# A decoder layer on eight cores: twelve loads of the weight stream issued by ScalarE on its own queue

## The chip, the cores and the metric

The kernel runs on the eight cores of one Trainium2 chip at once. Each core has its own engines: TensorE (PE), VectorE (DVE), ScalarE (ACT), GpSimd (POOL) and SyncE (SP), and 16 DMA engines that bring data from memory into the core's on-chip memory. A DMA is issued by an engine's sequencer; here SP and ACT issue them, each on a queue of its own. The metric is the device time of the slowest core in microseconds (us), lower is better.

## The reference

One decoder layer for 256 tokens of width 2048, in float32:

```
h = RMSNorm(x);  proj = h @ w_in          # one wide input projection, cut into 18 parts
NSA: compressed + selected + window attention over 8 heads, gated per head, times SiLU(nz)
DSA: indexer -> top-64 keys per query -> attention over 8 heads, times SiLU(dz)
y = sigmoid(mg_nsa) * (o_nsa @ w_up_nsa) + sigmoid(mg_dsa) * (o_dsa @ w_up_dsa)
x = x + y @ w_out
x = x + (p @ w_ple_proj) * sigmoid(RMSNorm(x) @ w_ple_gate)
```

Nearly all bytes are weights, about 147 MB for each core, each read once.

## The kernel before

A core computes 64 of the 256 tokens and half of the columns of most products. The weights come as a stream of 143 **chunks**, mostly of 1024 KB ([128 partitions, 2048 values]), in the order in which TensorE uses them. The blocks and their first chunks are small 0, iq 1, nq 9, kc 17, nz 21, mg0 29, ks 37, c1 41, c2 45, dq 49, dk 57, dz 61, kw 69, mg1 73, mg2 81, mg3 89, un0 97, ud0 101, un1 105, ud1 109, out0 113, out1 121, ple 129, ga 130, gb 138 (to 142). Chunk 129 has 1024 KB too, the eight ga chunks have 768 KB, gb has three of 512 KB and two of 256 KB.

**The ring.** Chunks go into a ring of 12 slots (`RING`), chunk c into slot c % 12. From chunk 2 to 127 two chunks travel in one load of 2048 KB (`PAIRED`; 128 rows of 16 KB), named here by its even first chunk; chunk 128 is a load of 1024 KB (rows of 8 KB) by itself. TensorE raises `chunk_used` by one after the last matmul of each chunk. The issuer of a load (c, n) waits until `chunk_used` has reached c + n - 12, that is until the slots are free, and TensorE waits on `landed[slot]` before a chunk. SP issues all of these loads, in order (lines 294 to 299), and after them three of the four stores of the output.

**TensorE** runs the blocks in order. `own` (L886) computes a chunk in two halves of the 128 output rows; in the profile a chunk of 1024 KB is 8 matmuls (x8). Between the chunks it runs small pieces by hooks: within mg1, mg2 and mg3 (24 chunks, numbered m = 0 to 23, so chunk 73 + m) it runs the attention. Head pair j (0 to 3) has four visits, after chunk m = 3 + 5j (visit 1: scores), 4 + 5j (visit 2: transposes of the probabilities), 6 + 5j (visit 3: products with V) and 7 + 5j (visit 4: transposes of the output). The gates' products at the end (ga, gb) use x2T, which is made of the results of out0 and out1; out1 ends with chunk 128.

**ScalarE** follows the same order. In a loop over m it does its part of the visits: at visit 1 the exponentials (L542, L544), at visit 2 the copies probT, prob_cT and probT (L547, L549, L550; TensorE's visit 3 waits for them), at visit 4 the copies into oT. After m = 7, 15 and 23 it does `merge_gate`. Ahead of the loop stands `keys_turned` of kw, the copy into kT. At the start of the kernel ACT issues three loads of its own: vec (53.5 KB), pT (64 KB) and w2 (256 KB), of 128 rows each, beside SP's first three, two halves of x_t (1024 KB each) and w_small (832 KB), also of 128 rows each.

Of the kernel before, what the change touches and what calls it, by code (L numbers as in the profile page):

```python
# [66 lines left out]
START, END = {}, {}  # L67
# [5 lines left out]
RING = 12  # L73
PAIRED = range(2, N_COMMON + 16, 2)
LOADS = [(c, 2 if c in PAIRED else 1) for c in range(N_CHUNKS) if c - 1 not in PAIRED]


def _landings():

    count, of = [0] * RING, {}  # L80
    for first, n in LOADS:
        count[first % RING] += 1
# [34 lines left out]
def build(nc, x_t, vec_d, p_t, w2_d, w_small, w_stream, w_gate, w_ple, out):  # L117
    ctx = ExitStack()

    def sb(name, shape, stack=None, dtype=F32):  # L120
        return (stack or ctx).enter_context(nc.sbuf_tensor(name, shape, dtype))

    def sem(name):
        return ctx.enter_context(nc.semaphore(name))

    with ctx:
        with ExitStack() as raw:
            ring = sb("ring", [P, RING, CHUNK], raw)
# [68 lines left out]
        ple = sb("ple", [P, N])  # L197
# [49 lines left out]
        landed = [sem(f"landed{s}") for s in range(RING)]  # L247
        chunk_used = sem("chunk_used")
# [22 lines left out]
        def bank_of(name, t=0):  # L271
            return (TURN[name] + t) % NACC

        sources = {0: w_small}
# [5 lines left out]
        for name, (cols, kts) in GATES.items():  # L280
            for i, n in enumerate(kts):
                size = n * 2 * (cols.stop - cols.start)
                sources[START[name] + i] = w_gate[:, at:at + size]
                at += size

        block = ctx.enter_context(nc.Block())


        @block.sync
        def _(sp):  # L290
            for c in range(2):
                sp.dma_start(hT[:, 8 * c:8 * c + 8, :], x_t[c].rearrange("p (k t) -> p k t", t=T)).then_inc(x_in[c], 16)
            for c, n in LOADS:
                if c + n > RING:

                    sp.wait_ge(chunk_used, c + n - RING)
                src, slot = sources[c], c % RING
                dst = ring[:, slot:slot + 2, :].rearrange("p c n -> p (c n)") if n == 2 else ring[:, slot, 0:src.shape[-1]]
                sp.dma_start(dst, src).then_inc(landed[slot], 16)

            for n, name, half in ((0, "ga", 0), (0, "ga", 1), (1, "gb", 0)):
                cols = GATES[name][0]
                sp.wait_ge(out_ready, n + 1)
                sp.dma_start(out[:, half * N + cols.start:half * N + cols.stop],
                             g_t[half * OWN:(half + 1) * OWN, cols]).then_inc(stored, 16)
            sp.wait_ge(stored, 64)
# [88 lines left out]
        def _(act):  # L395
# [5 lines left out]
            def turned(b, n, dst, src, scale=1.0):  # L401

                act.wait_ge(filled[b], n)
                s.activation(dst, src, ACT.Copy, scale=scale).then_inc(drained[b], 1)  # L404
# [95 lines left out]
            def merge_gate(n):  # L500
                b = bank_of(f"mg{n}")
                act.wait_ge(chunk_used, END[f"mg{n}"])
                s.activation(mg_t[n][:, :], acc[b][:, :], ACT.Tanh, scale=half_rstd_x[:, 0:1]).then_inc(acc_out[b], 1)
# [12 lines left out]
            src = aux[BO][0:NBP, :].rearrange("p (a n) -> p a n", a=2)  # L516
# [20 lines left out]
            def attend(j, visit):  # L537
                if visit == 1:

                    for br in range(3):  # L540
                        act.wait_ge(neg_ready, 2 * j + (1 if br < 2 else 2))
                        s.activation(prob[:, br, :], prob[:, br, :], ACT.Exp, bias=neg_mx[:, br:br + 1],  # L542
                                     accum_out=rowsum[:, br + 1 if br < 2 else 3:br + 2 if br < 2 else 4]).then_inc(exp_ready, 1)
                    s.activation(prob_c[:, :], prob_c[:, :], ACT.Exp, bias=neg_mx[:, 3:4],  # L544
                                 accum_out=rowsum[:, 0:1]).then_inc(exp_ready, 1)
                if visit == 2:
                    turned(BT, T_ATT + 2 * j, probT[:, 0:2, :, :], aux[BT][:, :].rearrange("p (b k n) -> p b k n", b=2, k=TT))  # L547
                    act.wait_ge(filled[BO], O_ATT + j)
                    s.activation(prob_cT[:, :], aux[BO][0:NC, T:T + P], ACT.Copy)  # L549
                    s.activation(probT[:, 2, :, :], aux[BO][:, 0:T].rearrange("p (k n) -> p k n", k=TT),  # L550
                                 ACT.Copy).then_inc(drained[BO], 1)
                if visit == 4:
                    act.wait_ge(filled[BT], T_ATT + 2 * j + 1)
                    for m in range(2):
                        e = s.activation(oT[:, m, j:HEADS:HG, :], aux[BT][:, m * P:(m + 1) * P].rearrange("p (g t) -> p g t", g=GROUPS),
                                         ACT.Copy)
                    e.then_inc(drained[BT], 1)

            for m in range(24):
                if m in VISITS:  # L560
                    attend(*VISITS[m])
                if m % 8 == 7:
                    merge_gate(1 + m // 8)

            for pr in range(2):
                turned(BT, T_Y + pr, yT[:, 8 * pr:8 * pr + 8, :].rearrange("p (h c) t -> p c h t", h=2),
                       aux[BT][:, :].rearrange("p (c h t) -> p c h t", c=4, h=2))
            b = bank_of("ple")
            act.wait_ge(chunk_used, END["ple"])
            s.activation(ple[:, :], acc[b][:, :], ACT.Copy, scale=0.5).then_inc(acc_out[b], 1)  # L570
# [2 lines left out]
            for name, (cols, _) in GATES.items():  # L573
                act.wait_ge(chunk_used, END[name])
                s.activation(g_t[:, cols], acc[bank_of(name)][:, 0:cols.stop - cols.start], ACT.Tanh, scale=half_rstd[:, 0:1]).then_inc(g_tanh, 1)
# [6 lines left out]
        def _(dve):  # L582
# [266 lines left out]
            for n, (cols, _) in enumerate(GATES.values()):  # L849
                dve.wait_ge(g_tanh, n + 1)  # L850
                v.scalar_tensor_tensor(out=g_t[:, cols], in0=g_t[:, cols], scalar=1.0, in1=ple[:, cols], op0=ALU.add,
                                       op1=ALU.mult).then_inc(g_step, 1)
                dve.wait_ge(g_step, n + 1)
                v.tensor_tensor(g_t[:, cols], g_t[:, cols], x2[:, 0, cols], ALU.add).then_inc(out_ready, 1)
# [400 lines left out]
```

## Time and profile before

| | before |
|---|---|
| time, median of 3 runs (us) | 446.5 |
| lowest to highest (us) | 444.69 to 447.24 |
| the profiled execution's own time (us) | 446.19 |
| its span, slowest core (us) | 444.4 |
| TensorE busy | 387.9 us, 87% |
| VectorE, ScalarE, GpSimd busy | 25%, 20%, 4% |
| DMA | 147.55 MB, mean 332 GB/s |

The span runs from the first to the last instruction of the slowest core; what is between it and the execution's time lies around the instructions. In the profile L299 is line 299 of the kernel. A busy share counts the time in which an engine had an instruction in work; matmuls are pipelined, so a busy TensorE is not one at its peak. "SPq" and "ACTq" are the sequencers of SP and ACT when they issue a DMA, and "PEld" is TensorE's weight load.

### The profile page before, as it was taken

The page shows a single profiled execution, that of the slowest core. Times are in us where ns is not written, and L with a number is a line of the kernel's source. Part 1 is how long each engine was busy: PE and PEld are TensorE (multiplying, and loading weights), DVE is VectorE, ACT ScalarE, POOL GpSimd, SP SyncE. Part 2 cuts the span into 40 slices and gives each one's busy share as a digit, 9 for nine tenths or more (in the row PEclk, how much of TensorE's full clock was granted, in tenths as well). Part 3 has the DMA queues.
Part 4 walks back from the last instruction along what each step waited for, and adds up shares of the span by engine and source line. Part 5 has one row for each costly group of instructions (what it writes and reads, how often), then busy time and mean ns, then how long its engine had stood idle before and what let it go on. Part 6 is the DMA issues. An engine that isn't in the chain of part 4 may idle for free.

```text
span 444.4 us, 4620 instructions; the slowest of 8 cores (442.3 to 444.4 us)
## 1 busy us (share of the span) xinstructions
PE 387.9 (87%) x1965; PEld 197.1 (44%) x1965; DVE 111.1 (25%) x231; ACT 87.3 (20%) x151; POOL 18.6 (4%) x49
## 2 busy tenths in 40 slices
PE   0599997999999999989999999999985788675965
PEld 0594332885334874237836844344421223121323
DVE  2924205554004211025214412232200101010101
ACT  2803115111122301124225222331200000000000
POOL 3001000100400001001010010000000000000010
PEclk9999888788888888889999999999998979899999
DMA  7999999999999999999999999999999999999994
GB/s 215 328 338 346 332 341 348 344 336 335 333 344 333 338 347 339 339 345 345 346 342 333 352 338 347 338 333 348 341 348 342 342 344 344 342 347 331 330 334 135
DMA packets 12581, 147.55 MB, mean 332 GB/s; under 512 B 1552, under 2 KB 1936, under 8 KB 3856
## 3 DMA queue, kind: packets, MB, share of 16 engines
q1 hardware_dynamic: 12048, 146.84, 97.1%
q10 hardware_dynamic: 512, 0.42, 0.4%
q8 instruction: 15, 0.25, 0.2%
q14 instruction: 6, 0.05, 0.0%
HBM read 146.99 MB, written 0.26 MB: 331 GB/s over the span
## 4 chain that ended last, share of the span: by engine, by line
PE 54%; DMA 34%; DVE 6%; issue 3%; ACT 3%; POOL 0%; DVEq 0%; ACTq 0%
DMA ring<-in_w_stream 27%; PE acc L886 24%; PE acc L905 7%; PE acc L907 7%; PE acc L906 7%; DMA ring<-in_w_gate 5%; PE acc L941 2%; DMA vec<-in_vec 2%; PE acc L921 2%; DVE x_own L603 1%; PE aux_s L1058 1%; ACT prob L542 1%; DVE w_lo L721 1%; ACT w_hi L426 1%; PE aux_t L956 1%
## 5 line engine op out<-in xcount | busy, mean ns | idle before, releaser
L886 PE MATMUL acc<-ring,h_own 128*64 128x512 f32 x576 | 145.0, 653 | 0.3 <-DMA ring<-in_w_stream 0.3
L886 PEld LDWEIGHTS acc<-ring,h_own 128*64 128x64 f32 x576 | 41.4, 146 | 82.2 <-issue 79.9
L905 PE MATMUL acc<-w_hi,hT_hi 128*128 128x512 f32 x128 | 54.5, 425 | 5.1 <-DVE w_lo L721 5.1
L907 PE MATMUL acc<-w_lo,hT_hi 128*128 128x512 f32 x128 | 53.8, 420 | 0.0
L906 PE MATMUL acc<-w_hi,hT_lo 128*128 128x512 f32 x128 | 53.7, 419 | 0.0
L721 DVE TENSOR_TENSOR w_lo<-ring,w_hi 128x2048 fp32r<-128x2048 f32 x16 | 36.7, 2292 | 54.9 <-ACT w_hi L426 54.9
L886 PE MATMUL acc<-ring,oT 128*64 128x512 f32 x128 | 34.4, 684 | 11.6 <-DMA ring<-in_w_stream 11.5
L886 PE MATMUL acc<-ring,yT 128*64 128x512 f32 x128 | 31.1, 627 | 13.1 <-DMA ring<-in_w_stream 13.1
L426 ACT ACTIVATE w_hi<-ring 128x2048 fp32r<-128x2048 f32 x16 | 30.6, 1914 | 54.8 <-PE acc L907 35.1
L905 PEld LDWEIGHTS acc<-w_hi,hT_hi 128*128 128x128 f32 x128 | 26.6, 208 | 14.8 <-issue 8.7
L907 PEld LDWEIGHTS acc<-w_lo,hT_hi 128*128 128x128 f32 x128 | 26.6, 208 | 5.5
L906 PEld LDWEIGHTS acc<-w_hi,hT_lo 128*128 128x128 f32 x128 | 26.6, 208 | 5.4
L941 PE MATMUL acc<-ring,hT 128*128 128x64 f32 x64 | 14.2, 423 | 16.1 <-DMA ring<-in_w_small 15.8
L886 PEld LDWEIGHTS acc<-ring,oT 128*64 128x64 f32 x128 | 9.7, 155 | 35.4 <-DMA ring<-in_w_stream 17.8
L886 PEld LDWEIGHTS acc<-ring,yT 128*64 128x64 f32 x128 | 8.9, 142 | 32.5 <-DMA ring<-in_w_stream 17.3
L941 PEld LDWEIGHTS acc<-ring,hT 128*128 128x128 f32 x64 | 13.8, 331 | 16.3 <-DMA ring<-in_w_small 15.8
L886 PE MATMUL acc<-ring,x2T 128*64 128x384 f32 (+1 forms) x128 | 16.1, 387 | 5.4 <-DMA ring<-in_w_gate 5.2
L817 DVE SCALAR_TENSOR_TENSOR mg_t<-mg_t,acc 128x512 f32<-128x512 f32 x4 | 2.7, 687 | 45.9 <-PE acc L886 45.9
L886 PEld LDWEIGHTS acc<-ring,x2T 128*64 128x64 f32 x128 | 7.5, 136 | 13.7 <-DMA ring<-in_w_gate 7.7
L404 ACT ACTIVATE yT<-aux_t 128x512 f32<-128x512 f32 x2 | 1.2, 597 | 51.6 <-PE aux_t L930 51.6
L828 DVE TENSOR_SCALAR x<-acc 128x512 f32<-128x512 f32 x2 | 1.4, 690 | 36.3 <-PE acc L886 36.3
L702 DVE TENSOR_TENSOR junk<-k_nat 128x512 f32<-128x512 f32 x3 | 2.1, 692 | 27.6 <-ACT v_nat L414 27.6
(192 smaller groups left out, 249.2 us busy)
## 6 DMA issues: line engine op xcount, KB each, us to landing
ring<-in_w_stream SPq DMA_DIRECT2D x63, 2048.0 KB, 24.8
ring<-in_w_gate SPq DMA_DIRECT2D x8, 768.0 KB, 29.0
hT<-in_x_t SPq DMA_DIRECT2D x2, 1024.0 KB, 9.2
ring<-in_w_stream SPq DMA_DIRECT2D x2, 1024.0 KB, 24.5
ring<-in_w_gate SPq DMA_DIRECT2D x3, 512.0 KB, 23.3
ring<-in_w_ple SPq DMA_DIRECT2D x1, 1024.0 KB, 33.3
ring<-in_w_small SPq DMA_DIRECT2D x1, 832.0 KB, 14.1
ring<-in_w_gate SPq DMA_DIRECT2D x2, 256.0 KB, 20.5
```

What stands on the lines that cost most here:

```text
L426: s.activation(w_hi[:, i % HI, :], ring[:, c % RING, :], ACT.Copy).then_inc(w_rounded, 1)
L542: s.activation(prob[:, br, :], prob[:, br, :], ACT.Exp, bias=neg_mx[:, br:br + 1], accum_out=rowsum[:, br + 1 if br < 2 else 3:br + 2 if b ...
L603: v.scalar_tensor_tensor(out=x_own[:, kts, :], in0=src, scalar=one, in1=x_own[:, kts, :], op0=ALU.mult, op1=ALU.add).then_inc(x_picked if ...
L721: v.tensor_tensor(w_lo[:, slot, :], ring[:, slot, :], w_hi[:, i % HI, :].bitcast(F32), ALU.subtract).then_inc(w_split, 1)
L886: e = mm.matmul(o[half * OWN:(half + 1) * OWN, 0:width], src[:, kt, :], w[:, (2 * k + half) * width:(2 * k + half + 1) * width], start=(kt ...
L905: mm.matmul(o[t][:, :], high, w_hi[:, i % HI, cols], start=(kt == 0), stop=False)
L906: mm.matmul(o[t][:, :], low, w_hi[:, i % HI, cols], start=False, stop=False)
L907: e = mm.matmul(o[t][:, :], high, w_lo[:, slot, cols], start=False, stop=(kt == KD - 1))
L921: e = mm.matmul(o[tile * NBP:(tile + 1) * NBP, 0:HID], xf[:, kv, pos, :], w[:, k * HID:(k + 1) * HID], start=(pos < 4), stop=(pos >= CLEN ...
L941: mm.matmul(o[:, t * ID:(t + 1) * ID], hT[:, kt, t * P:(t + 1) * P], w[:, kt * SMALL:kt * SMALL + ID], start=(kt == 0), stop=(kt == KD - 1))
L956: e = mm.matmul(aux[BT][:, 0:T], ones[:, :], sq_sum[:, c, :], start=(c == 0), stop=(c == 3))
L1058: e = mm.matmul(aux[b][half * OWN:(half + 1) * OWN, out_cols], stationary[:, half * OWN:(half + 1) * OWN], moving[half], start=starts[0], ...
```

## The change

From chunk 84 on every second load goes to ACT: 84, 88, 92, ... 124 (2048 KB each) and 128 (1024 KB), twelve in all. SP passes over these and goes on with 86, 90, ..., 126, and all from 129 on. Waits, sources, slots and semaphores of the loads are the same as before. In ACT's program a load stands behind ACT's part of the steps m = 0, 4, 8, 12, 16 and 20, three behind the loop (108, 112, 116), two between the two copies into yT (120, 124) and one (128) behind them.

```diff
+ACT_FIRST, ACT_STEP = 84, 4
+BY_ACT = {c: n for c, n in LOADS if c in range(ACT_FIRST, START["ple"], ACT_STEP)}
...
+        def ring_slots(c, n):
+            slot = c % RING
+            return ring[:, slot:slot + 2, :].rearrange("p c n -> p (c n)") if n == 2 else ring[:, slot, 0:sources[c].shape[-1]]
...
             for c, n in LOADS:
+                if c in BY_ACT:
+                    continue
                 if c + n > RING:
 
                     sp.wait_ge(chunk_used, c + n - RING)
-                src, slot = sources[c], c % RING
-                dst = ring[:, slot:slot + 2, :].rearrange("p c n -> p (c n)") if n == 2 else ring[:, slot, 0:src.shape[-1]]
-                sp.dma_start(dst, src).then_inc(landed[slot], 16)
+                sp.dma_start(ring_slots(c, n), sources[c]).then_inc(landed[c % RING], 16)
...
+            def loads(first, last):
+
+                for c in range(first, last + 1, ACT_STEP):
+                    act.wait_ge(chunk_used, c + BY_ACT[c] - RING)
+                    act.dma_start(ring_slots(c, BY_ACT[c]), sources[c]).then_inc(landed[c % RING], 16)
+
             for m in range(24):
                 if m in VISITS:
                     attend(*VISITS[m])
                 if m % 8 == 7:
                     merge_gate(1 + m // 8)
+                if m % ACT_STEP == 0:
+                    loads(ACT_FIRST + m, ACT_FIRST + m)
+            loads(ACT_FIRST + 24, ACT_FIRST + 32)
 
             for pr in range(2):
+                if pr:
+                    loads(ACT_FIRST + 36, ACT_FIRST + 40)
                 turned(BT, T_Y + pr, yT[:, 8 * pr:8 * pr + 8, :].rearrange("p (h c) t -> p c h t", h=2),
                        aux[BT][:, :].rearrange("p (c h t) -> p c h t", c=4, h=2))
+            loads(ACT_FIRST + 44, ACT_FIRST + 44)
```

## Rows read from the trace of the kernel before

**Rows 1.** The cores: median span and granted clock of each die.
```profile
die 0 (median of its cores): 443.6 us, clock 0.913
die 1 (median of its cores): 443.8 us, clock 0.913
```
**Rows 2.** The page: DMA in 40 slices; queues with packets, MB, share.
```profile
DMA  7999999999999999999999999999999999999994
...
q1 hardware_dynamic: 12048, 146.84, 97.1%
```
**Rows 3.** The waits of SP's queue: us in total, times, longest.
```profile
SPq L299 <- PE acc L886: 284.5, 60, 32.6
```
**Rows 4.** Line 299: issues with duration in ns (min/median/max), and to landing.
```profile
L299 SPq DMA_DIRECT2D ring<-in_w_stream x65: 327/328/1204, 2.1 to 381.3; - x65
L299 SPq DMA_DIRECT2D ring<-in_w_gate x13: 327/635/4178, 389.2 to 420.1; - x13
...
DMA to landing us min/median/max: 10.7/24.9/44.7
```
**Rows 5.** Line 299 again, two single loads: 82, then 128.
```profile
L299 SPq DMA_DIRECT2D ring<-in_w_stream x1: 328/328/328, 253.9 to 253.9; - x1
...
DMA to landing us min/median/max: 19.5/19.5/19.5
...
L299 SPq DMA_DIRECT2D ring<-in_w_stream x1: 328/328/328, 381.3 to 381.3; - x1
...
DMA to landing us min/median/max: 31.9/31.9/31.9
```
**Rows 6.** The chain that ended last: start us, us, what (load 126, load 140).
```profile
377.51 32.98 DMA ring<-in_w_stream
...
415.94 22.86 DMA ring<-in_w_gate
...
438.85 1.99 PE acc L886 x32
```
**Rows 7.** TensorE in order of time: start us, us, what (idle before).
```profile
282.29 1.92 PE L886 MATMUL acc<-ring,h_own 128*64 128x512 f32 x8
...
289.02 1.48 PE L1058 MATMUL aux_s<-v_nat,probT 128*64 128x128 f32 x24
...
304.67 1.94 PE L886 MATMUL acc<-ring,h_own 128*64 128x512 f32 x8
...
335.47 3.65 PE L886 MATMUL acc<-ring,oT 128*64 128x512 f32 x16 [2.60 <-DMA ring<-in_w_stream]
341.47 5.23 PE L886 MATMUL acc<-ring,oT 128*64 128x512 f32 x16 [2.35 <-DMA ring<-in_w_stream]
```
**Rows 8.** ScalarE in order of time: start us, us, what.
```profile
265.42 0.69 ACT L404 ACTIVATE kT<-aux_t,k_gain 128x512 f32<-128x512 f32 x1 [4.41 <-PE aux_t L930]
...
285.81 0.36 ACT L550 ACTIVATE probT<-aux_o 128x256 f32<-128x256 f32 x1
...
441.91 0.54 ACTq L578 DMA_DIRECT2D out_cols<-g_t  x1
```
**Rows 9.** DMA issues by line: KB each, us from issue to landing.
```profile
ring<-in_w_small SPq DMA_DIRECT2D x1, 832.0 KB, 14.1
w<-in_w ACTq DMA_DIRECT2D x1, 256.0 KB, 14.3
...
vec<-in_vec ACTq DMA_DIRECT2D x1, 53.5 KB, 7.7
```
**Rows 10.** Stretches: us, busy of each engine, PEclk, DMA share, GB/s.
```profile
12.00:16.00 4.00, 0.22 (x1) 0.22 (x2) 3.86 (x7) 3.91 (x8) 0.00 (x0) 1.00 1.00 323
270.00:410.00 140.00, 115.08 (x626) 42.62 (x624) 19.32 (x75) 16.03 (x55) 0.00 (x0) 0.95 1.00 342
301.00:322.00 21.00, 20.81 (x147) 9.21 (x145) 5.22 (x24) 4.54 (x16) 0.00 (x0) 1.00 1.01 347
```
**Rows 11.** The stretch in which the gates are computed, same columns.
```profile
417.00:437.00 20.00, 14.80 (x89) 5.63 (x87) 1.06 (x3) 1.11 (x3) 1.16 (x4) 1.00 0.97 321
```

## The prediction, made before the changed kernel ran

> **What bounds the kernel now.** I read the cores first: the two dies lie 0.2 us apart at the same granted clock, so the slowest core can stand for all [rows 1]. The page comes next. The 16 DMA engines are busy in nine tenths or more of 38 of the 40 slices, and SP's queue alone, which carries the weights, fills 97.1% of their time [rows 2]. Which of the two bounds the end is told by the waits. SP waits 284.5 us for TensorE to give ring slots back, so it is never late by its own doing [rows 3]. Such a wait looks like a bound of TensorE, but each load lands 24.9 us (median) after its issue [rows 4]. That is how a full queue looks. Load 82 lands at 253.9 + 19.5 = 273.4 us [rows 5] and load 126 at 377.5 + 33.0 = 410.5 us [rows 6], with 22 loads of 2.10 MB from the one to the other: 6.23 us for each. So 19.5 us of waiting is three loads and 33 us is five. The DMA engines always have something queued.
>
> In the chain of waits these loads come again and again, as whole waits of 33.0 us and 22.9 us [rows 6]. In the blocks behind the attention TensorE is idle before its matmuls because of the stream, 2.60 and 2.35 us in two of them. Two chunks (one load) cost TensorE 3.65 us against the 6.23 us that bring them [rows 7]. So **the span is the bytes of the stream over its rate, plus a tail**: load 140 lands at 438.8 us, the last 32 matmuls end at 440.8 [rows 6], and the last store is issued at 441.9 us [rows 8]. A change helps if it raises the rate or shortens that tail; it hurts if it lowers the rate, lets the queues run dry, or makes TensorE late by more than it can win back before the last load.
>
> **Step 1, the issues.** Eleven loads of 2 MB and one of 1 MB (84, 88, ... 128) go from SP to ACT. On SP an issue takes 0.33 us at the median [rows 4], so SP loses 12 x 0.33 = 3.9 us. It was waiting anyway, so the gain is nothing. On ACT an issue took 0.54 us at the end of the kernel [rows 8]. The twelve cost ACT 4.0 to 6.5 us. Five stand in the attention (m = 0, 4, 8, 12, 16), a sixth at m = 20, and six behind it, where ACT sits idle. The tightest place is m = 8: ACT comes to it when the exponentials of head pair 1 are done, issues, and only then copies probT, prob_cT and probT, of which the last ended at 286.2 us. What waits for the copies is visit 3 on TensorE at 289.02 us [rows 8, 7]. Cover 2.8 us against 0.54. The longest issue of a stream load on SP was 1.2 us, in the first burst [rows 4], and would be covered too. SP's gate issues reach 4.18 us with about ten loads outstanding on its queue; ACT never has more than three, so I leave that price out of the sum. Path: 0.
>
> The queues it is moved past: on ACT, load 84 stands behind kT, which is done at 266.1 us [rows 8]; its gate, chunk 73, is the first of the attention and passed some us before. Load 92 stands behind the exponentials of head pair 1 in the same way. SP in turn issues 86, 90, ... no longer behind ACT's loads. With three loads in the queues a few us of delay leave none empty: 0.
>
> **Step 2, the order of landing.** This is the real change. The trace has a place where both queues are full: the start. ACT's first load, vec (53.5 KB, 128 rows), lands 7.7 us after its issue, and its third, w2 (256 KB, 128 rows), 14.3 us; SP's third, w_small (832 KB, 128 rows), 14.1 us [rows 9]. The third issues of both stand at about 1.7 us, so the two land together, though SP's queue had moved 2.9 MB by then and ACT's 0.4. Were the queues served by bytes or in order of issue, vec would have landed far sooner. They are served row by row in turn, whatever the size of a row. Hence, with 16 KB rows on both, each queue gets half the rate as soon as ACT has a load in it.
>
> At 266.1 us SP's queue holds about 1 us of load 80 (273.4 - 6.2 = 267.2), then 82 and 86; ACT's 84 is served beside them. Load 84 lands at 266.1 + 2 x 6.23 = 278.6 us, where it was due at 273.4 + 6.2 = 279.6. Load 82 needs 1.18 loads of SP's queue at half rate: 266.1 + 2 x 1.18 x 6.23 = 280.8 us, 7.4 us later than before. Its matmuls started at 282.29 us [rows 7], so 1.5 us of its margin of 8.9 are left. From there SP's loads land every 12.5 us (86 at 293, 90 at 306, 94 at 318, 98 at 331 us), each with one of ACT's some 2 us ahead of it. The first to be late is 90, whose matmuls started at 304.67 us [rows 7]: about 1 us. From 306 us TensorE waits for every second load and then works four chunks at once (7.3 us of 12.5). It runs up to 6 us later than before; the DMA engines do as much as before, since at every moment at least one queue holds a load. A later TensorE issues later by up to 6 us, against 24.9 to 33 us of queue. Middle: 0.
>
> **Step 3, the end.** What counts is when out1 is done, as the gates' matmuls need x2T. Loads 126 and 128 share the engines, and SP's next loads stand behind 126, so nothing that is not needed is served first: 126 lands when all bytes up to 128 are there, at 381.3 + 31.9 = 413.2 us, where 128 landed before [rows 5]. Then three chunks at 1.83 us end out1 at 418.7 us, where it was 415.9 (the issue that it releases) [rows 6]: **+2.8 us**. The longer pauses may also drop the clock once more. A pair of chunks that ran partly at the lower level took 5.23 instead of 3.65 us, and over the whole stretch from 270 to 410 us 0.95 was granted [rows 7, 10]: **+1.6 us**, so 4.4 in all. Cover: from 417 to 437 us TensorE is busy 14.8 of 20 us [rows 11], so it can win back **5.2 us** while the gates land on their old schedule (they are all SP's, in order, behind the same bytes). 2.8 or 4.4 are both under it. The last landings stay, and the tail behind them too.
>
> **Sum** against the profiled execution (446.2 us, its span 444.4 and 1.8 around it): 0 + 0 + 0 = 446.2 us. It lies 0.3 us under the median of the three runs, 446.5, which I give as the forecast. About 0.5%, 2.2 us, is what a measurement of this kernel can tell from no change.
>
> What the change surely frees is SP's issue time, 0.33 us a load, and SP spends 284.5 us in waits [rows 3, 4]. The Trainium skill (DMA: Bandwidth & Descriptors, "Issuing engines are not separate DMA queues") speaks against any gain too: loads issued from several engines run on the same 16 DMA engines, and only issue time is saved. By it the sum is the same 446.2 us, and on the issues the trace agrees.
>
> **The rivals.**
> *Alternating costs rate (slower).* With ACT's third small load in the queue, from 12 to 16 us, the engines moved 323 GB/s, against 347 in the best long stretch [rows 10]. That is 4 x 24/347 = 0.28 us for 128 / 16 = 8 rows of ACT on each engine, 0.035 us a turn. ACT's 12 loads have 96 such turns: **+3.3 us, 449.5**. For it: two streams at once are seen nowhere else. Against it: the small rows themselves explain a lower rate. If all 147 us from 266 to 413 ran at 323 instead of 342 GB/s it would be +8.6 us, 454.8. It decides from 2.2 us on.
> *ACT's queue falls behind (slower).* If 128 is served after ple and ga.0 (1024 + 768 KB, 5.4 us at 342 GB/s), it lands at 418.6 and out1 ends at 420.4, 4.5 us late; with a drop of the clock 6.1, which is 0.9 over the cover, and with a second 2.5: **447.1 to 448.7**. Against it: at 266 us ACT starts with an empty queue and SP with 2.2 loads, so ACT is ahead.
> *Two queues raise the rate (faster).* The best long stretch has 347 GB/s, the mean of 270 to 410 us is 342 [rows 10]. At 347 over 147 us it is -2.1 us: **444.1**. For it: 21 us at that rate occur with one queue. Against it: the engines are busy 1.00 of the time with one queue [rows 10], so there is no gap to fill.
> The Trainium skill (the same page, "Bandwidth") puts what a core gets from its memory at about 358 GB/s; an estimate from it would be 147 x (1 - 342/358) = -6.6 us. No long stretch here shows such a rate.
>
> **Numbers.** Forecast 0.62, alternating costs rate 0.19, ACT's queue behind 0.07, higher rate 0.12. The range goes from 443.5 (the faster case and a little) to 451.5 us (above 449.5, not the far bound). Of the first rival's share a little stays within 0.5%, and of the forecast's a little falls outside on either side: faster 0.12, same 0.63, slower 0.25. The likeliest case's own range is 445 to 448 us.
>
> **What would show it.** Right: ACT's queue has 12 loads more, its attention rows are unmoved but for 0.5 us; loads 84 and 82 land within 3 us of each other near 280 us; waits of TensorE on the stream begin near 306 us and come in half as many, twice as long; out1 ends 3 to 4.5 us later; GB/s as before; the last load lands near 440 us. Wrong: a rate under 335 GB/s between 270 and 410 us, DMA share under 0.97 there, ACT issues of several us, or no wait of TensorE between ga.4 and gb.2.

## The result: 449.1 us, 0.6% slower than before

The changed kernel takes 449.14 us (median of nine executions, 447.95 to 449.69), the kernel before on the same chip 446.5 us. The ratio is 1.0063, with a 95% interval of 1.0046 to 1.0079. A ratio compares only executions in which neither die lags at a lower clock, so it can differ a little from that of the medians. The forecast of 446.5 us named the wrong case: a loss of 0.6% is more than the 0.5% that was forecast as "no change", and the interval leaves no room for 1.000. The time itself lies inside the range. The profiled execution took 449.14 us as well, its slowest core, core 1, 447.3 us.

First the cores, which answer to [rows 1]:

```profile
core 1: 447.3 us, clock 0.879
...
core 5: 441.3 us, clock 0.926
...
die 0 (median of its cores): 445.5 us, clock 0.896
die 1 (median of its cores): 444.2 us, clock 0.924
```

The cores no longer agree: core 5 is 6 us faster than core 1. So the loss does not come to every core alike. The page, in 40 slices of 11.2 us and by queue, against [rows 2]:

```profile
DMA  7999999999999999999999997999999999999995
GB/s 216 332 343 336 344 340 336 344 333 349 340 347 327 340 347 349 341 343 346 347 344 340 350 334 233 315 329 330 346 346 330 347 344 338 343 341 341 322 338 181
...
q1 hardware_dynamic: 10320, 122.72, 80.8%
q10 hardware_dynamic: 2240, 24.53, 16.3%
```

The second queue carries what it was meant to: 24.1 MB less on SP's (146.84 - 122.72), and a sixth of the engines' time on ACT's. But the digit of slice 25 (268 to 280 us) is a 7, and 233 GB/s is moved there. The three slices behind it have 315 to 330. The kernel before has a 9 throughout [rows 2]. Stretches of core 1 show the place (columns as in [rows 10]):

```profile
0.00:236.00 236.00, 209.11 (x1005) 120.97 (x1007) 74.44 (x129) 59.20 (x80) 16.31 (x43) 0.88 0.99 336
...
236.00:259.00 23.00, 23.00 (x92) 16.63 (x89) 9.77 (x5) 7.19 (x6) 0.00 (x0) 0.87 1.00 342
262.00:282.00 20.00, 19.80 (x120) 9.22 (x120) 4.27 (x17) 5.22 (x16) 1.20 (x2) 0.97 0.83 277
...
269.00:271.00 2.00, 2.00 (x12) 0.75 (x10) 0.69 (x1) 0.28 (x1) 0.19 (x1) 1.00 0.17 74
271.00:273.00 2.00, 2.00 (x16) 0.89 (x14) 0.00 (x0) 0.41 (x1) 0.00 (x0) 1.00 0.44 131
...
282.00:312.00 30.00, 29.88 (x190) 12.95 (x188) 7.51 (x38) 8.16 (x28) 0.00 (x0) 0.91 0.99 323
312.00:410.00 98.00, 80.51 (x367) 27.52 (x365) 10.76 (x33) 5.78 (x18) 0.00 (x0) 0.84 1.00 342
...
417.00:437.00 20.00, 19.32 (x92) 6.99 (x88) 2.08 (x4) 0.77 (x2) 1.15 (x4) 0.86 1.00 330
```

The same core of the kernel before:

```profile
0.00:236.00 236.00, 216.38 (x1017) 122.53 (x1019) 75.98 (x130) 59.62 (x80) 16.27 (x43) 0.86 0.99 333
...
236.00:259.00 23.00, 23.00 (x102) 18.07 (x98) 8.09 (x5) 6.91 (x5) 0.00 (x0) 1.00 0.99 341
262.00:282.00 20.00, 19.79 (x129) 8.52 (x127) 4.92 (x23) 4.68 (x15) 1.20 (x2) 1.00 0.99 339
282.00:312.00 30.00, 29.56 (x201) 12.76 (x198) 9.20 (x49) 8.79 (x32) 0.00 (x0) 1.00 1.00 341
312.00:410.00 98.00, 72.50 (x349) 24.27 (x351) 8.07 (x17) 4.02 (x12) 0.00 (x0) 0.95 1.00 342
```

For four microseconds the DMA engines were short of work: busy 0.17 of the time in the first two and 0.44 in the next. On all eight cores of this profile kw ran at 0.84 to 0.87, and six of them have a share of 0.77 to 0.96 from 262 to 282 us. On core 1 the loss in bytes is 20 x (339 - 277) / 342 = 3.6 us, and the 30 us behind it lose 30 x (341 - 323) / 342 = 1.6 us more; from 312 us on the rates are equal. That is 5.2 us, and core 1 ends 3.2 us after its span before (444.1). The other 2 us lie ahead of the changed loads: up to 236 us this execution had already moved 236 x (336 - 333) = 0.7 MB more, which is 2.1 us.

Why the queues were dry, ACT's rows tell:

```profile
270.72 0.69 ACT L412 ACTIVATE kT<-aux_t,k_gain 128x512 f32<-128x512 f32 x1 [4.41 <-PE aux_t L950]
270.75 0.33 ACTq L571 DMA_DIRECT2D ring<-in_w_stream  x1
...
277.05 0.27 ACT L557 ACTIVATE prob_cT<-aux_o 15x128 f32<-15x128 f32 x1
277.06 0.33 ACTq L571 DMA_DIRECT2D ring<-in_w_stream  x1
```

Load 84 is issued at 270.75 us, just behind the start of kT, and ACT had stood 4.41 us in kT's wait for TensorE. Compare [rows 8]: the wait is the same 4.41 us, but it ended at 265.42 us there. This time TensorE ran through the kw projection at 0.87 of its clock (between its two levels, 1.2 and 2.4 GHz), where the profile of before has 1.00, so all of this lies 5 us later. And the loads ahead of it: SP's issue of load 82, SP's of 86, and ACT's of 84 (as [rows 5]):

```profile
L307 SPq DMA_DIRECT2D ring<-in_w_stream x1: 328/328/328, 258.4 to 258.4; - x1
...
DMA to landing us min/median/max: 12.7/12.7/12.7
...
L307 SPq DMA_DIRECT2D ring<-in_w_stream x1: 327/327/327, 270.1 to 270.1; - x1
...
DMA to landing us min/median/max: 13.7/13.7/13.7
...
L571 ACTq DMA_DIRECT2D ring<-in_w_stream x1: 334/334/334, 270.7 to 270.7; - x1
...
DMA to landing us min/median/max: 19.1/19.1/19.1
```

Load 82 landed 12.7 us after its issue, at 271.1: **two loads of 6.23 us were in the queue, not the three (19.5 us) of [rows 5]**. The next issue of any engine came at 270.1 us. Load 84 could go once chunk 73 was used, some 4 us before its issue. Last, the waits of TensorE on core 1 from 322 to 445 us, of after and of before, and the chain that ended last, of after:

```profile
PEld acc L906 <- DMA ring<-in_w_stream: 24.0, 7, 5.7
```

```profile
PEld acc L886 <- DMA ring<-in_w_stream: 35.8, 14, 4.0
```

```profile
310.61 28.59 DMA ring<-in_w_stream
...
412.69 9.79 PE acc L906 x40
422.49 19.02 DMA ring<-in_w_gate
441.55 1.99 PE acc L906 x32
```

The waits are half as many, 7 for 14, and all seven are for loads of ACT. Out1 ends near 422.4 us, 6.5 us after its 415.9 [rows 6] (on core 1 of the kernel before it was 416.4), and the end is still a landing with 1.99 us of matmuls behind it.

### The profile page after: what moved, and what is told of

Read it like the earlier page. It is cut to its first block, busy times and chain, and to the rows that moved or that the text cites. A ratio compares the mean times of both kernels' runs of the same rounds, so it can differ in the third digit from the quotient of the medians.

```text
span 447.3 us, 4620 instructions; the slowest of 8 cores (441.3 to 447.3 us)
## 1 busy us (share of the span) xinstructions
PE 396.5 (89%) x1965; PEld 202.8 (45%) x1965; DVE 111.2 (25%) x231; ACT 87.3 (20%) x151; POOL 18.7 (4%) x49
## 3 DMA queue, kind: packets, MB, share of 16 engines
q1 hardware_dynamic: 10320, 122.72, 80.8%
## 4 chain that ended last, share of the span: by engine, by line
PE 58%; DMA 34%; issue 2%; DVE 2%; ACT 2%; POOL 0%; SPq 0%; DVEq 0%; ACTq 0%
DMA ring<-in_w_stream 27%; PE acc L906 26%; PE acc L925 8%; PE acc L926 7%; PE acc L927 7%; DMA ring<-in_w_gate 4%; DMA ring<-in_w_small 3%; PE acc L961 3%; PE aux_s L1078 1%; PE acc L941 1%; DVE w_lo L741 1%; PE aux_t L950 1%; ACT w_hi L434 1%; PE aux_t L976 1%; PE acc L968 1%
## 5 line engine op out<-in xcount | busy, mean ns | idle before, releaser
L925 PE MATMUL acc<-w_hi,hT_hi 128*128 128x512 f32 x128 | 55.9, 437 | 5.1 <-DVE w_lo L741 5.1
L926 PE MATMUL acc<-w_hi,hT_lo 128*128 128x512 f32 x128 | 55.2, 431 | 0.0
L927 PE MATMUL acc<-w_lo,hT_hi 128*128 128x512 f32 x128 | 55.0, 430 | 0.0
L906 PE MATMUL acc<-ring,oT 128*64 128x512 f32 x128 | 35.6, 713 | 11.5 <-DMA ring<-in_w_stream 11.5
L906 PE MATMUL acc<-ring,yT 128*64 128x512 f32 x128 | 33.7, 679 | 6.7 <-DMA ring<-in_w_stream 6.7
L925 PEld LDWEIGHTS acc<-w_hi,hT_hi 128*128 128x128 f32 x128 | 27.5, 215 | 14.7 <-issue 8.9
L927 PEld LDWEIGHTS acc<-w_lo,hT_hi 128*128 128x128 f32 x128 | 27.6, 216 | 5.8
L926 PEld LDWEIGHTS acc<-w_hi,hT_lo 128*128 128x128 f32 x128 | 27.5, 215 | 5.5
L906 PEld LDWEIGHTS acc<-ring,yT 128*64 128x64 f32 x128 | 9.9, 156 | 27.7 <-issue 18.9
```

The costliest lines, as they stand in the source:

```text
L906: e = mm.matmul(o[half * OWN:(half + 1) * OWN, 0:width], src[:, kt, :], w[:, (2 * k + half) * width:(2 * k + half + 1) * width], start=(kt ...
L925: mm.matmul(o[t][:, :], high, w_hi[:, i % HI, cols], start=(kt == 0), stop=False)
L926: mm.matmul(o[t][:, :], low, w_hi[:, i % HI, cols], start=False, stop=False)
L927: e = mm.matmul(o[t][:, :], high, w_lo[:, slot, cols], start=False, stop=(kt == KD - 1))
```

## The experiments

**Theory H (the hole).** Load 84 inherits kT's wait. Where kw ran slowly the queue holds two loads, and 4 us of delay let it run dry. **Theory A (alternating).** Two queues served in turn move fewer bytes a second, all the way; the first rival's mechanism. **Theory E (the end).** The pairs land late and TensorE doesn't catch up at the gates. Unless said otherwise an edit stands against the changed kernel, and a ratio is over the kernel before on the same chip.

**First chip: the kernel before again, and load 84 alone.**

> The kernel before, unchanged, as the control on the same chip with a profile of its own. Both theories: ratio 1.00, within 0.3%. The trace is to tell whether the weight products of kw end at 261 us at full clock or near 266 us at the lower clock here too, and whether the DMA engines then stay busy: the hole theory (the queues ran dry because load 84 was issued behind kT) expects no stretch of 2 us under 250 GB/s between 262 and 280 us even with kw at the lower clock, because SP issues load 84 the moment chunk 73 is done.

It was 447.76 us, ratio 1.0011 (0.9988 to 1.0033): no change, as it should be.

```
+            loads(ACT_FIRST, ACT_FIRST)      # ahead of keys_turned(WIN, T_KW); the function moves up with it
...
-                if m % ACT_STEP == 0:
+                if m % ACT_STEP == 0 and m:
```

> The changed kernel with one edit: ACT issues load 84 ahead of the copy into kT instead of behind it, so about 4 us earlier, when chunk 73 is done. Hole theory: the stretch under 250 GB/s near 270 us is gone, load 84 lands ahead of or with 86, and the time is that of the kernel before, ratio 0.998 to 1.002. Rate theory (two queues in turn cost rate everywhere): the rate from 280 to 410 us stays lower and the ratio stays at 1.005 to 1.007.

Measured 449.4 us, 1.0036 (1.0022 to 1.0050), between what the two theories gave. No core has a hole, and yet it is slower: from 312 to 410 us its cores move 338 to 339 GB/s where those of the kernel before had 340 to 342.

```
-BY_ACT = {c: n for c, n in LOADS if c in range(ACT_FIRST, START["ple"], ACT_STEP)}
+BY_ACT = {c: n for c, n in LOADS if c in range(ACT_FIRST + 4, START["ple"], ACT_STEP)}
...
-                if m % ACT_STEP == 0:
+                if m % ACT_STEP == 0 and m:
```

> The changed kernel with load 84 left to SP; ACT issues 88, 92, ... 128 as before. Hole theory: no hole near 270 us, ratio 0.998 to 1.002, though eleven of the twelve loads still alternate. Rate theory: 1.005 to 1.007, as eleven twelfths of the turns are left.

Measured 448.53 us, 1.0020 (1.0004 to 1.0036), again with a lower rate, 338 to 341. So A is real, some 0.2 to 0.4% here, but smaller than the 1.005 to 1.007 that it was given. Then the delay without the second queue, in the kernel before:

```
             for c, n in LOADS:
+                if c == 84:
+                    sp.wait_ge(filled[BT], T_KW)
```

> The kernel before (all loads on SP) with one wait more: SP issues load 84 only when TensorE has filled the bank for kT, which is what ACT's issue waited for. One queue, no alternation. Hole theory: the same hole near 270 us on the cores whose kw ran at the lower clock, and the same loss as the change or more, ratio 1.004 to 1.010, since 86 now stands behind 84 too. Rate theory: 1.000 to 1.002.

Measured 448.33 us, 1.0015 (1.0001 to 1.0029). That is A's range and not H's, so the time doesn't speak for H here; the profile does. Its slowest core is core 1, with a span of 448.2 us:

```profile
262.00:282.00 20.00, 19.79 (x121) 9.22 (x121) 4.27 (x17) 5.23 (x16) 1.20 (x2) 1.00 0.82 273
282.00:312.00 30.00, 29.61 (x199) 12.75 (x198) 9.02 (x43) 8.09 (x28) 0.00 (x0) 1.00 0.99 320
```

It has the changed kernel's hole (0.82 and 273 GB/s, against 0.83 and 277) with one queue, and the weak stretch behind it too, then 343 GB/s from 312 us on. Six cores have none (0.99 to 1.00 from 262 to 282 us), and core 0 has a short one. So the hole needs a late issue, not a second queue.

**Second chip: the change again, and how much goes to ACT.**

> The change itself on the chip of the first four experiments, where the kernel before ends kw near 261 us instead of 266 us. Two costs are supposed by now: the hole (load 84 late behind kT, on cores whose kw ran at the lower clock) and the alternation (339 to 340 GB/s from 312 to 410 us in the two kernels with two queues, 342 in the one with one queue). If both are real: on cores with kw done by 263 us no hole, about 339 GB/s from 312 us on, ratio 1.003 to 1.005 like the kernel with an early load 84. If the hole alone is real: ratio 1.000 to 1.002.

This is another chip than that of the first four experiments, so the change has no ratio beside their 1.0020 and 1.0036. Measured 451.6 us, 1.0074 (1.0028 to 1.0120). Its profile holds both cases side by side. Core 0, and then core 2:

```profile
236.00:259.00 23.00, 23.00 (x88) 15.61 (x87) 9.28 (x5) 9.35 (x7) 0.00 (x0) 0.81 1.01 347
262.00:282.00 20.00, 20.00 (x91) 9.91 (x90) 4.27 (x17) 4.45 (x14) 1.20 (x2) 0.81 0.67 215
282.00:312.00 30.00, 29.61 (x197) 12.86 (x198) 7.51 (x38) 8.27 (x31) 0.00 (x0) 1.00 0.99 325
```

```profile
236.00:259.00 23.00, 23.00 (x103) 17.59 (x103) 7.41 (x5) 5.95 (x7) 0.00 (x0) 1.00 0.99 341
262.00:282.00 20.00, 19.71 (x134) 8.84 (x133) 5.66 (x31) 6.17 (x21) 0.00 (x0) 1.00 0.99 346
282.00:312.00 30.00, 29.48 (x198) 12.89 (x198) 7.77 (x40) 9.00 (x34) 0.00 (x0) 1.00 1.00 342
```

A kw projection at a granted clock of 0.81 goes with 215 GB/s behind it and a span of 450.7 us; one at 1.00 with 346 GB/s and 441.2 us. Six cores are like core 2 (441.1 to 443.4 us), and core 1 is like core 0 (448.1). Here the rate from 312 us on shows no cost of alternating (341 to 343 GB/s on all eight).

```
-ACT_FIRST, ACT_STEP = 84, 4
+ACT_FIRST, ACT_STEP = 84, 2
...
-                    loads(ACT_FIRST + 36, ACT_FIRST + 40)
+                    loads(ACT_FIRST + 34, ACT_FIRST + 40)
...
-            loads(ACT_FIRST + 44, ACT_FIRST + 44)
+            loads(ACT_FIRST + 42, ACT_FIRST + 44)
```

> ACT issues all loads from 84 to 128, SP the rest: the issues of ACT and its lateness are there (twice as many), but the two queues never alternate except at the two hand-overs. Alternation theory: the rate from 312 to 410 us is back at 342 to 343 GB/s and what is left is lateness, ratio 1.000 to 1.003. If ACT's issues themselves cost (a slower queue, issues that hold its own work up): ratio 1.004 or more.

Measured 453.27 us, 1.0135 (1.0075 to 1.0195), the largest loss of all, where at most 1.003 was expected with the rate restored. The rate is indeed 342 to 344 GB/s from 312 to 410 us. The slowest core, core 4 (451.4 us), has a deep hole (a share of 0.65, kw at 0.81), but cores 6 and 7 end at 449.1 and 448.1 us without one. Here the end fails too. The chain of core 0:

```profile
377.39 44.95 DMA ring<-in_w_stream
422.39 4.94 PE acc L906 x24
...
430.97 10.12 PE acc L906 x104
```

SP has nothing to wait behind, so its gates are served beside ACT's last stream loads, and out1's last chunks land after 420 us. TensorE then does its last 104 matmuls without one wait: it is the bound from 431 us on, and the engines fall to 295 GB/s from 417 to 437 us. That is theory E's mechanism, which the change itself doesn't reach.

```
-BY_ACT = {c: n for c, n in LOADS if c in range(ACT_FIRST, START["ple"], ACT_STEP)}
+BY_ACT = {c: n for c, n in LOADS if c in range(ACT_FIRST + 24, START["ple"], ACT_STEP)}
...
-                if m % ACT_STEP == 0:
-                    loads(ACT_FIRST + m, ACT_FIRST + m)
```

> ACT issues only 108, 112, ... 128, where it has no other work, so none is late; SP the rest. Alternation from about 330 to 415 us only. Alternation theory: half the turns and about half the loss of rate, 340 GB/s from 330 to 410 us, ratio 1.001 to 1.003. Hole alone: 1.000.

Measured 445.35 us, 0.9988 (0.9948 to 1.0028), which can't tell half the cost of alternating from none. Core 4 of its profile ran kw at 0.81:

```profile
236.00:259.00 23.00, 23.00 (x88) 15.67 (x85) 9.37 (x5) 9.26 (x7) 0.00 (x0) 0.81 1.00 341
262.00:282.00 20.00, 20.00 (x91) 9.91 (x91) 4.28 (x17) 4.54 (x14) 1.20 (x2) 0.81 0.87 288
```

Up to here this kernel issues as the one before does, load 84 on SP as soon as its gate opens. So the low clock alone makes a small hole (0.87), and the change deepens it (0.67 and 0.72 on cores 0 and 1 above).

```
+                if c == 84:
+                    sp.wait_ge(exp_ready, 4)      # in the kernel before, some 6 us later still
```

> The kernel before, all on SP, but load 84 waits until the exponentials of head pair 0 are done, about 271 us instead of 261, so 86 is late too. Hole theory: three loads are queued at 261 us (18 us), minus 10 us of delay, minus the 4 to 6 us by which the fastest DMA engines are ahead: a small hole or none where kw ends at 261 us, and a hole of 5 us and more where it ends at 266 us; ratio 1.000 to 1.006. It tells how near the edge the ring is. If a drained queue costs more than its idle time (a lower rate for some 30 us after it, as two cores showed), the loss in span exceeds the idle time of the DMA engines.

It has no ratio: of its six executions only one, of 448.6 us, can be compared. In its profile all eight cores have a hole (shares of 0.76 to 0.91 from 262 to 282 us) though kw ran at full clock, and then the weak stretch, with a single queue and nothing else changed. Core 0:

```profile
262.00:282.00 20.00, 19.78 (x127) 8.38 (x125) 5.15 (x22) 4.68 (x15) 1.20 (x2) 1.00 0.78 256
282.00:312.00 30.00, 29.61 (x204) 12.91 (x200) 9.37 (x50) 8.34 (x30) 0.00 (x0) 1.00 1.00 333
312.00:410.00 98.00, 73.57 (x341) 24.46 (x341) 8.07 (x17) 4.47 (x14) 0.00 (x0) 0.91 1.00 344
```

**Third chip: kw made longer by hand.** No edit here sets the granted clock, but its effect on kw can be had otherwise. Fifteen matmuls that nothing reads stand in the kw projection, five in each of three steps, so that chunk 73 is used 2 to 4 us later:

```
+            def more(i):
+                if i < 3:
+                    for _ in range(5):
+                        mm.matmul(aux[BS1][:, :], hT_hi[:, 0, 0:P], ..., start=True, stop=True)
...
-            every("kw")
+            every("kw", more)
```

> The kernel before with 15 more matmuls of 128x512 in kw (into a bank that is free), about 4 us of TensorE at full clock, so that chunk 73 is done near 265 us on every core instead of on some. Hole theory: SP issues 84 at that moment, the queue has just not run dry, DMA idle under 1 us from 255 to 285 us on most cores, ratio 1.000 to 1.003. If TensorE's time in kw costs by itself: ratio up to 1.009.

> The same 15 matmuls in the changed kernel. Hole theory: now all eight cores have what two had, 4 to 7 us of idle DMA engines between 262 and 282 us, ratio 1.010 to 1.016, 4 us and more above the kernel before with the same matmuls. Alternation alone: not more than 1.004 above it.

> The same 15 matmuls, and ACT issues load 84 ahead of the copy into kT. Hole theory: like the kernel before with the same matmuls, within 0.3% of it, idle under 1 us. Alternation or ACT's queue as such: as late as the changed kernel.

> The same 15 matmuls, all loads on SP, load 84 waiting for what ACT's issue waits for. Hole theory: the hole of the changed kernel with one queue, ratio 1.010 to 1.018, a little more than the changed kernel's because 86 stands behind 84. If two queues are needed for the loss: like the kernel before.

In that order: 448.43 us, 0.9996 (0.9968 to 1.0025); 449.94 us, 1.0052 (1.0020 to 1.0084); 448.91 us, 0.9999 (0.9970 to 1.0028); 449.99 us, 1.0025 (0.9993 to 1.0057). A longer kw costs the kernel before nothing and leaves the change a loss, and with the early issue none is measured. But the forecast of 1.010 to 1.016 for the change missed, and its profile has no deep hole (DMA share 0.97 to 1.01 from 262 to 282 us), so this dose was at the edge and the profile doesn't show where its 0.5% comes from. With the wait on SP's queue the hole is plain: cores 2 and 3, with chunk 73 used near 270 us, have shares of 0.77 and 0.73, and spans of 449.3 and 451.0 us. The ratio of that kernel, forecast at 1.010 to 1.018, can't be told from no change.

**Fourth chip: alternating, with no hole.**

> The kernel before as a control with a profile of its own: ratio 1.000 within 0.3%, no hole, and the rate from 312 to 410 us of one queue on this chip.

> The change itself. Hole theory: ratio 1.004 to 1.008, the loss on the cores whose kw ends after 264 us; cores with kw done by 262 us show no idle DMA engines near 270 us. Alternation alone: all cores alike, 1.001 to 1.003.

> The change with load 84 issued ahead of the copy into kT. Hole theory with a small cost of alternating: 1.001 to 1.003, thus at least half of the change's loss is gone. Hole alone: 1.000. If the early issue takes nothing back: like change_third.

> ACT issues 108, 112, ... 128 alone, none late. Cost of alternating: about half of two_queues_early84's loss, 1.0005 to 1.002; none: 1.000. The rate from 330 to 410 us against that of before_third tells it better than the time does: 340 against 342 GB/s, or equal.

In that order: 447.93 us, 0.9999 (0.9981 to 1.0017); 448.85 us, 1.0021 (1.0004 to 1.0038); 448.70 us, 1.0024 (1.0012 to 1.0035); 448.24 us, 1.0001 (0.9973 to 1.0029). Here kw ran at 1.00 on every core of the change's profile, and no core has a hole. Without one the change and its version with the early issue cost the same 0.2%. The last kernel, with half the turns, has 337 to 342 GB/s, and its ratio can't tell half the cost from none. Core 0 from 312 to 410 us, first of the change, then of the kernel before:

```profile
312.00:410.00 98.00, 71.04 (x344) 23.66 (x342) 8.07 (x17) 3.76 (x11) 0.00 (x0) 0.95 0.99 339
```

```profile
312.00:410.00 98.00, 76.75 (x357) 25.57 (x357) 8.06 (x17) 3.70 (x10) 0.00 (x0) 0.91 1.00 342
```

The eight cores have 339 to 342 GB/s with the change and 341 to 343 without. From 342 to 340 over the 147 us of two queues is 147 x 2 / 342 = 0.9 us, about the 0.2% measured.

**Fifth chip: the hole by hand, a larger dose.** Ten matmuls in each of the three steps, so that chunk 73 is used at 266 to 269 us, as with the low clock:

```
-                    for _ in range(5):
+                    for _ in range(10):
```

> The changed kernel with 30 more matmuls in kw (about 8 us), so that every core is where the cores with a low clock were, chunk 73 done near 269 us. Hole theory: DMA share 0.65 to 0.75 and 215 to 265 GB/s from 262 to 282 us on all cores, ratio 1.012 to 1.020.

> The same, with load 84 issued by ACT ahead of the copy into kT. Hole theory: the issue is 4.4 us earlier, so about 4 us of the hole are gone and 2 to 3 us stay (one core of the kernel that leaves 84 to SP showed 0.87 of DMA share with kw done at 270 us), ratio 1.005 to 1.011, 3 to 5 us below the other kernel. If lateness of ACT is not the cause: equal times.

Measured 451.86 us, 1.0077 (1.0047 to 1.0107), and 449.95 us, 1.0041 (1.0019 to 1.0063). Core 2 of both from 262 to 312 us, 84 behind kT and then 84 early (the clock was 1.00 in kw on both):

```profile
262.00:282.00 20.00, 19.78 (x103) 9.29 (x102) 4.28 (x17) 5.23 (x16) 1.20 (x2) 1.00 0.85 278
282.00:312.00 30.00, 29.61 (x220) 13.68 (x216) 7.52 (x38) 8.09 (x28) 0.00 (x0) 1.00 0.99 328
```

```profile
262.00:282.00 20.00, 19.78 (x107) 9.14 (x107) 4.27 (x17) 5.22 (x16) 1.20 (x2) 1.00 1.00 340
282.00:312.00 30.00, 29.61 (x218) 13.62 (x216) 8.02 (x40) 8.09 (x28) 0.00 (x0) 1.00 1.00 341
```

At a full clock in kw every core of the first is short of work (share 0.85 to 0.97) and none of the second (0.98 to 1.00). The place of one issue makes it. The difference of the medians is 1.9 us, and the lowest time of the first, 450.78 us, lies above ten of the twelve of the second. It is less than the 3 to 5 us expected, as the holes are: the expected shares were 0.65 to 0.75. The 0.4% that the second still loses isn't divided between alternating and the added matmuls, as the kernel before didn't run with this dose.

## Why the prediction was wrong

**The step that failed** is the second half of step 1, on the queues moved past: "With three loads in the queues a few us of delay leave none empty: 0." That ACT's load 84 would stand behind kT was seen, and that its gate passed some microseconds before. The depth was not. It was read from one issue of one core of one execution, load 82 in [rows 5], in which kw ran at full clock. Where kw runs at 0.81 to 0.87, TensorE gives the slots back later, SP issues 82 only 12.7 us before it lands, and the queue is dry by the time of kT. The term was not 0 but, on the slowest core, 3.6 us in the hole and 1.6 in the weak stretch behind it; 3.2 us of it show in the span, as this execution was 2.1 us ahead before. A hole was also made with one queue, and without a lower clock, and taken away by an earlier issue, so the late issue is shown as a cause. Not all of core 1's hole need be the change's: at a clock of 0.81 two cores of a kernel that issues 84 on SP at once had shares of 0.87 and 0.90. The profile of before had the sign that the clock falls in places: 0.95 is the mean from 270 to 410 us [rows 10], and I used it for step 3 only.

A second term was put at nothing as well, the "Middle: 0" of step 2: on two chips alternating costs 0.2 to 0.4% where no core has a hole. In the profile of this comparison it doesn't show, as the rates from 312 to 410 us are those of before.

**The rest of step 1** held. An issue on ACT takes 0.33 us; the one at 277.06 us runs beside the copy that started at 277.05, and is covered.

**Step 2** had the mechanism right and the order wrong. TensorE's waits came half as often and lasted longer, and from 312 us on the rate of this profile is the old one. But on core 1 load 82 had landed alone at 271.1 us (forecast 280.8), 86 landed at 270.1 + 13.7 = 283.8 us and 84 at 270.7 + 19.1 = 289.8. ACT was behind, not 2 us ahead, as its first issue came after SP's, and every wait for the stream from 322 us on was for a load of ACT. The first wait in the chain also ended at 339 us, where I had set the first near 306.

**Step 3** had the right end with wrong sizes. Out1 ended 6.5 us late, or 6.1 against the same core (forecast 2.8, or 4.4 with the clock), which is more than the cover of 5.2 us. The last wait for the stream ended at 412.7 us, close to the 413.2 of the forecast, but it was for ACT's load 124, with five chunks (x40, 9.8 us) left and not three (5.5 us). What kept the end from TensorE is that the last gate lands later as well, at 441.5 us where it was 438.8 [rows 6]: TensorE was busy 19.3 of the 20 us from 417 to 437 us at a clock of 0.86 and idle again from 436.3 us on, for a gate. So the end is still a landing. What lies beyond the cover is the kernel with every load on ACT.

**The rivals.** Alternating costs rate, as the first one said, but 0.2% on the fourth chip (0.2 to 0.4% on the first, nothing to be seen in the rates on the second, nor in the ratio of 0.9999 on the third), where it was priced at 3.3 us. That its 449.5 us lies next to the measured 449.1 is luck. The price from the start of the kernel, 0.035 us a turn, was some four times too high: the 0.9 us of the fourth chip over 96 turns is 0.009 us. ACT's queue behind its place came true by the delay of 84 and stayed under the cover. A higher rate was never seen. The Trainium skill (DMA: Bandwidth & Descriptors, "Issuing engines are not separate DMA queues") says that transfers from any engine run on the same 16 DMA engines, and that only issue time is saved. The traces agree: no core of a kernel with two queues moved more than 344 GB/s from 312 to 410 us, and with one the cores had 339 to 345.

**What stays open.** How the 2.6 us of the first comparison divide between late issue, lower clock and alternating: of its nine executions one is profiled, in which the hole and the weak stretch are enough for all of core 1's loss. How often kw runs slowly in the kernel before, and what that costs it, isn't known either: all its profiles have kw at 1.00. On the second chip its executions spread from 444.35 to 450.8 us, and those of the change from 446.22 to 453.14. Nor is it known why alternating costs rate on some chips only.

## What to carry to other kernels

Before an issue is moved behind a compute engine's work, write down what that engine waits for just ahead of it, and compare that with the shallowest moment of the queue, not with its median: the shortest time from issue to landing, over all cores and with the stages ahead of it at their lower clock. By these runs a load that fills a ring is best issued by an engine that has nothing else to wait for, or ahead of the wait. A second queue on a stream that already fills the DMA engines gained nothing clear of noise in any run here, and cost up to 0.4%, even without a late issue.

## What the runs showed of the hardware

- **After a queue had run dry, the rate stayed low for a while**, with the engines busy 0.99 to 1.00 of the time. Cores with a share of 0.94 or less from 262 to 282 us had 320 to 337 GB/s from 282 to 312 us, in one queue as in two, and 337 to 345 from 312 us on. Cores with 0.99 and more had 333 to 346 from 282 to 312 us, but for the one with a short hole named below. Most of it is in the first 10 us: with the latest issue on SP the eight cores had 307 to 322 GB/s from 282 to 292 us and 331 to 341 in the next 10. A short hole is enough: core 0 of the kernel with the late wait on SP was down to a share of 0.83 from 266 to 270 us only, and had 321 GB/s from 282 to 312. No run tells the cause.
- **Two queues of 16 KB rows cost about 0.2% of this kernel's time** on two chips (1.0020 to 1.0036 in four comparisons). On a third they cost nothing that shows in the rate, and on a fourth, with 15 matmuls more in kw, nothing that shows in the time (0.9999, 0.9970 to 1.0028).
- **Issues of the gates on SP became short**: at most 328 ns in the changed kernel (core 1), where they reached 4178 [rows 4]. It gains nothing, as SP was waiting anyway.
